# The front of an encoder kernel in another order: value chunks ahead of the compressed keys and queries

### What is the reference?

```
def even_mixer(h, w_in, q_norm, w_q_up, kv_norm, w_kv_up, w_out, ...):   # h = rmsnorm(x, ev_norm)
    z = h @ w_in
    c_q, c_kv, k_pe, qkv_b = split(z, [256, 384, 416])
    q_a = rmsnorm(c_q, q_norm) @ w_q_up
    kv  = rmsnorm(c_kv, kv_norm) @ w_kv_up          # k_nope, v_a
    k_pe = apply_rope(k_pe, cos_a, sin_a)
    o_a = mla_attention(q_nope, q_pe, k_nope, k_pe, v_a)
    q_b, k_b, v_b = qkv_b                           # rotary on q_b and k_b
    o_b = dilated_attention(q_b, k_b, v_b)
    return concatenate([o_a, o_b]) @ w_out
```

### What was edited?

Five value chunks (`vB` 0 to 4) come first, each loaded ahead of its part of x; then `ckv`, `kpe`, `cq`; then `vB` 5 and 6, `vA`, `vB` 7. ScalarE squares each input tile as soon as it has made its high part, and VectorE adds it up there. The steps of the norms hang on other slots. Core of the diff:

```
-    s = [("ckv", 0), ("ckv", 1), ("kpe", 0)] + [("cq", i) for i in range(4)] + [("vB", k) for k in range(6)]
-    s += [("vA", 0), ("vB", 6), ("vB", 7), ("A", 0), ("B", 0), ("A", 1)] + ...
+    s = [("vB", k) for k in range(5)] + [("ckv", 0), ("ckv", 1), ("kpe", 0)] + [("cq", i) for i in range(4)]
+    s += [("vB", 5), ("vB", 6), ("vA", 0), ("vB", 7)]
+    s += [("A", 0), ("B", 0), ("A", 1)] + ...
+FRONT_SPLITS = 7
-for _c in SPLIT[3:]:
+for _c in SPLIT[FRONT_SPLITS:]:
     SPLIT_AT.setdefault(_split_slot(_c), []).append(_c)
 # SyncE
             for n, (a, b) in enumerate(X_PARTS):
-                if n in (0, 2, 4):
-                    load(n // 2)
+                load(n)
                 sp.dma_start(x_all[:, a:b, :], xT[:, a:b, :]).then_inc(x_landed[n], 16)
-            for c in range(3, len(CHUNKS)):
+            for c in range(len(X_PARTS), len(CHUNKS)):
 # TensorE
                 elif phase == "vB":
+                    pe.wait_ge(xn_lo_done, i + 1)
-                if SLOTS[s] == ("vB", 2):     # rms by column: 4 matmuls
+                if SLOTS[s] == ("cq", 1):
                     pe.wait_ge(rms_done, 1)
-                if SLOTS[s] == ("vB", 2):     # sum of squares, keys
+                if SLOTS[s] == ("cq", 2):
                     pe.wait_ge(csq_done, 1)
-                if SLOTS[s] == ("vB", 3):     # sum of squares, queries
+                if SLOTS[s] == ("vB", 6):
                     pe.wait_ge(csq_done, 2)
-                if SLOTS[s] == ("cq", 1):
+                if SLOTS[s] == ("ckv", 0):
                     first_norm()
 # ScalarE
                 copy(xn_hi[:, k, :], x_all[:, k, :], gain[:, g:g + 1]).then_inc(xn_hi_done, 1)
-                if k in (3, 7):
-                    split(k // 4 + 1)
-            for k in range(KT):
+                if k < 4:
+                    split(SPLIT[k + 1])
+                if k in (5, 7):
+                    split(SPLIT[k // 2 + 3])
                 nc.scalar.activation(sq[:, k, :], x_all[:, k, :], ACT.Square).then_inc(sq_act, 1)
-                if past(s) == ("cq", 1):
+                if past(s) == ("ckv", 0):
                     root(rms[:], 3, S, "ev", DM)
-                if past(s) == ("vB", 0):
+                if past(s) == ("kpe", 0):
                     act.wait_ge(c_done, 1)
                     nc.scalar.activation(sq[:, 0, :], c_kv[:], ACT.Square).then_inc(csq_done, 1)
+                if past(s) == ("cq", 3):
                     act.wait_ge(c_done, 2)
                     nc.scalar.activation(halves(sq[:, 1, 0:2 * W], W), c_q[:], ACT.Square).then_inc(csq_done, 1)
-                if past(s) == ("vB", 2):
+                if past(s) == ("cq", 1):
                     root(sq[:, 2, :], 0, S, "kv", KVR)
-                if past(s) == ("vB", 3):
+                if past(s) == ("vB", 5):
                     root(sq[:, 3, 0:W], 2, W, "q", QR)
+                if past(s) == ("cq", 2):
                     act.wait_ge(cn_kv_done, 1)
                     copy(cn_kv_hi[:], c_kv[:]).then_inc(cn_hi_done, 1)
-                if past(s) == ("vB", 4):
+                if past(s) == ("cq", 2):
                     act.wait_ge(kpe_done, 1)
                     copy(kA[NOPE:QA]..., kpe[NOPE:QA, 0, :]...).then_inc(kpe_act, 1)
 # VectorE: xn_lo, splits and sums tile by tile as on ScalarE; then
-                if past(s) == ("cq", 1):
+                if past(s) == ("ckv", 0):
                     inverse(rms[:], "ev")
-                if past(s) == ("vB", 2):
+                if past(s) == ("cq", 0):
                     ...                       # rcol
-                if past(s) == ("vB", 0):
+                if past(s) == ("ckv", 1):
                     tt(c_kv[:], ps[:, 0, :], rms[:], mul).then_inc(c_done, 1)
+                if past(s) == ("cq", 3):
                     tt(c_q[:], halves(ps[:, 2, 0:2 * W], W), twice(rms[:, 0:W]), mul).then_inc(c_done, 1)
-                if past(s) == ("vB", 1):
+                if past(s) == ("kpe", 0):
                     ...                       # rotary key: three steps
-                if past(s) == ("vB", 2):
+                if past(s) == ("cq", 1):
                     inverse(sq[:, 2, :], "kv")
                     ...                       # c_kv scaled
-                if past(s) == ("vB", 3):
+                if past(s) == ("vB", 5):
                     inverse(sq[:, 3, 0:W], "q")
                     ...                       # cn_q, two steps
 # GpSimd
-                if past(s) == ("vB", 3):
+                if past(s) == ("cq", 2):
                     pool.wait_ge(cn_hi_done, 1)
                     low(cn_kv_lo[:], c_kv[:], cn_kv_hi[:]).then_inc(cn_lo_done, 1)
```

More of the change, by code:

```diff
@@ L64, in _slots @@
 def _slots():
-    s = [("ckv", 0), ("ckv", 1), ("kpe", 0)] + [("cq", i) for i in range(4)] + [("vB", k) for k in range(6)]
-    s += [("vA", 0), ("vB", 6), ("vB", 7), ("A", 0), ("B", 0), ("A", 1)] + [("B", i) for i in range(1, 6)] + [("A", 2)]
+    s = [("vB", k) for k in range(5)] + [("ckv", 0), ("ckv", 1), ("kpe", 0)] + [("cq", i) for i in range(4)]
+    s += [("vB", 5), ("vB", 6), ("vA", 0), ("vB", 7)]
+    s += [("A", 0), ("B", 0), ("A", 1)] + [("B", i) for i in range(1, 6)] + [("A", 2)]
     s += [("B", i) for i in range(6, 10)] + [("A", 3)] + [("B", i) for i in range(10, 16)] + [None, None]
@@ L1016, in _ @@
             act.dma_start(cst[:, 0:2 * P + NQ], consts).then_inc(cst_landed, 16)
-            split(0)
+            split(SPLIT[0])
             act.wait_ge(gain_landed, 16)
@@ L1362, in _ @@
                     op0=mul, op1=sub).then_inc(xn_lo_done, 1)
-                if k in (3, 7):
-                    split(k // 4 + 1)
-            for k in range(1, KT):
+                if k < 4:
+                    split(SPLIT[k + 1])
+                if k in (5, 7):
+                    split(SPLIT[k // 2 + 3])
+                if k == 0:
+                    continue
                 dve.wait_ge(sq_act, k + 1)
@@ L1404, in _ @@
                     split(c)
-                if past(s) == ("cq", 1):
+                if past(s) == ("ckv", 0):
                     inverse(rms[:], "ev")
-                if past(s) == ("vB", 2):
+                if past(s) == ("cq", 0):
                     dve.wait_ge(ss_done, SUM_AT["col"])
                     nc.vector.tensor_copy(rcol, ps[:, 3, 0:4]).then_inc(rcol_done, 1)
-                if past(s) == ("vB", 0):
+                if past(s) == ("ckv", 1):
                     dve.wait_ge(rms_done, 1)
+                    dve.wait_ge(chunk_used, after_chunk("ckv", 1))
                     tt(c_kv[:], ps[:, 0, :], rms[:], mul).then_inc(c_done, 1)
+                if past(s) == ("cq", 3):
                     dve.wait_ge(chunk_used, after_chunk("cq", 3))
                     tt(c_q[:], halves(ps[:, 2, 0:2 * W], W), twice(rms[:, 0:W]), mul).then_inc(c_done, 1)
-                if past(s) == ("vB", 1):
+                if past(s) == ("kpe", 0):
+                    dve.wait_ge(chunk_used, after_chunk("kpe", 0))
                     dve.wait_ge(tab_done, 1)
```

### Where does the old version spend its time?

The page is one execution under the profiler, slowest core; times in us unless marked ns, Lnnn a source line. Parts: engine busy times, 40 slices in busy tenths (PEclk is TensorE's granted clock), DMA queues, the critical chain, the costliest instruction groups (busy, mean ns, idle before and its releaser), DMA issues.

```text
span 464.0 us, 7361 instructions; the slowest of 8 cores (461.4 to 464.0 us)
## 1 busy us (share of the span) xinstructions
PE 436.4 (94%) x2762; PEld 348.7 (75%) x2762; DVE 267.5 (58%) x446; ACT 227.6 (49%) x405; POOL 61.5 (13%) x66
## 2 busy tenths in 40 slices
PE   1999999998999989899999999999989999899995
PEld 0688877776657979899999999999879994333531
DVE  1858556674554264899988885676657662312101
ACT  2833555665545355657766673565555542401201
POOL 1200503251434100060000000011100000000000
PEclk9999999999999999999999999999999999999999
DMA  7975223020134659999998778976499997999992
GB/s 192 324 237 153 69 76 118 24 68 1 45 112 153 216 163 314 323 344 330 323 359 262 245 223 265 323 238 216 169 302 326 348 355 242 316 337 343 323 326 87
DMA packets 33602, 106.61 MB, mean 230 GB/s; under 512 B 3936, under 2 KB 5728, under 8 KB 33568
## 3 DMA queue, kind: packets, MB, share of 16 engines
q1 hardware_dynamic: 32672, 104.72, 69.5%
q10 hardware_dynamic: 896, 1.44, 1.1%
HBM read 105.88 MB, written 0.26 MB: 229 GB/s over the span
## 4 chain that ended last, share of the span: by engine, by line
PE 83%; ACT 5%; DVE 4%; issue 3%; DMA 2%; POOL 1%; SPq 0%; ACTq 0%; DVEq 0%
PE ps L511 24%; PE ps L666 13%; PE ps L512 10%; PE ps L504 5%; PE ps L505 4%; PE ps L506 4%; PE ps L751 4%; PE ps L572 2%; PE ps L591 2%; DMA x_all<-in_xT 2%; PE ps L790 2%; PE ps L564 2%; ACT w_hi L886 1%; ACT sw L886 1%; PE ps L667 1%
## 5 line engine op out<-in xcount | busy, mean ns | idle before, releaser
L511 PE MATMUL ps<-xb,w_hi 128*128 128x368 f32 x240 | 70.6, 362 | 1.9 <-DVE w_lo L1162 0.9
L511 PE MATMUL ps<-xb,wf_hi 128*128 128x368 f32 x240 | 70.2, 361 | 0.7 <-DVE xb L1266 0.5
L512 PE MATMUL ps<-xb,w_lo 128*128 128x184 f32 x240 | 59.5, 248 | 0.0
L512 PE MATMUL ps<-xb,wf_lo 128*128 128x184 f32 x240 | 59.2, 247 | 0.0
L1162 DVE TENSOR_TENSOR w_lo<-w_raw,w_hi 128x512 fp32r<-128x512 f32 (+2 forms) x37 | 34.6, 941 | 22.6 <-ACT w_hi L886 22.5
L511 PEld LDWEIGHTS ps<-xb,w_hi 128*128 128x128 f32 x240 | 45.2, 188 | 2.9 <-DVE w_lo L1162 1.7
L511 PEld LDWEIGHTS ps<-xb,wf_hi 128*128 128x128 f32 x240 | 45.1, 188 | 1.4 <-DVE xb L1266 0.7
L512 PEld LDWEIGHTS ps<-xb,w_lo 128*128 128x128 f32 x240 | 45.9, 191 | 0.0
L512 PEld LDWEIGHTS ps<-xb,wf_lo 128*128 128x128 f32 x240 | 45.9, 191 | 0.0
L886 ACT ACTIVATE w_hi<-w_raw 128x512 fp32r<-128x512 f32 (+2 forms) x37 | 27.1, 741 | 13.9 <-PE ps L512 6.0
L504 PE MATMUL ps<-xn_hi,w_hi 128*128 128x512 f32 (+1 forms) x48 | 22.7, 474 | 11.0 <-DVE xn_lo L1361 10.8
(11 more groups left out here) (267 smaller groups left out, 990.9 us busy)
## 6 DMA issues: line engine op xcount, KB each, us to landing
w_early<-in_w_u SPq DMA_DIRECT2D x36, 512.0 KB, 14.6
w_early<-in_w_d SPq DMA_DIRECT2D x24, 512.0 KB, 12.0
w_raw<-in_w_u SPq DMA_DIRECT2D x19, 512.0 KB, 10.8
w_early<-in_w_c SPq DMA_DIRECT2D x12, 512.0 KB, 6.8
w_raw<-in_w_d SPq DMA_DIRECT2D x11, 512.0 KB, 9.4
w_late<-in_w_u SPq DMA_DIRECT2D x10, 512.0 KB, 16.9
w_raw<-in_w_B SPq DMA_DIRECT2D x16, 256.0 KB, 2.8
w_raw<-in_w_eo SPq DMA_DIRECT2D x8, 512.0 KB, 5.1
```

The source lines that it names most:

```text
L511: mm(halves(dst[:, 0:2 * n], n), lhs[0], pair, start=first, stop=False, skip_group_check=True)
L512: return mm(dst[:, 0:n], lhs[1], pair[:, 0, :], start=False, stop=final, skip_group_check=True)
```

### How fast was the old version?

| | us |
|---|---|
| median of 3 runs | 466.33 |
| lowest, highest | 465.89, 486.63 |
| the profiled execution's own time | 465.96 |
| its span, slowest core | 464.0 |

### What happened to the run time?

Change in run time: +5.0%.

The changed kernel takes 490.01 us (median of 5 runs, 488.93 to 507.42) against 466.87 us: 1.0498 of the time before, 95% interval 1.0475 to 1.0522. It is 23 us slower where 2 us were forecast.

A forecast was written before the change was run, and what follows sets the result against it. The prediction took TensorE, nearly always busy from the first mixer-A chunk on, to bound the kernel. From 466.3 us it took 2.3 gained at the start and added 4.6 of new wait: 468.6 us, range 465.0 to 472.0.

The forecast's parts named there:

- the front: TensorE's work up to the first mixer-A chunk, to about 59.8 us; how it is filled was taken as the question.
- a shift of the front: Beyond the first mixer-A chunk TensorE is nearly always busy, so moving that point moves the end by about as much.
- The term for the wait: Ahead of value chunk 6: ScalarE and VectorE need about 10 us, TensorE has 5.4 us of work, so 4.6 us lost.
- The gain at the start: Twelve products per input tile keep TensorE fed from 10.3 us; earlier clock rise and no gap save 2.3 us.
- 7 of 20 slow matmuls: At the start, the clock rises about 3 us earlier: 7 fewer slow matmuls of 0.19 us excess, 1.4 us saved.
- a gap of 0.9 us: TensorE's idle gap before 13.7 us at the start, claimed to go with the new order.
- the adverse case: Clock falls in the new wait, rises late at the start, copies behind vA delay mixer A: about 476 us; slower 0.03.
- The squares' sum: At the start, it moves off the path but was not on it, as TensorE did not wait there; no term.

### Why was the prediction wrong?

It forecast 468.6 us, no change by 2%, from two terms: 2.3 us gained at the start, 4.6 us lost in a new wait ahead of value chunk 6. Measured were 490.01 us. The main cause is TensorE's granted clock, which falls to 0.81 of its full speed for some 160 us on at least two cores in 14 of the 15 executions: 17 of the 23 us.

- **What it left out is the main cause.** The step that failed is that the new order changes only the length of the front, the work up to the first mixer-A chunk: the sum kept all matmuls at the pace of before and put a change of the clock under the fed start at nothing, without a reason. The granted clock fell from 1.00 to 0.81 about 6 us after TensorE had risen to its upper level (2.4 GHz), and stayed there for 160 us: matmuls 0.26 instead of 0.23 us apart, 18 us by that estimate. Repeats of the changed kernel show it without a model: executions in which any pair of neighbouring cores fell took 486.5 to 489.7 us, the one in which none fell took 472.08 us, beside 466.3 us of the kernel before. So of the 23 us some 17 are the fall and 6 the order. In the kernel before, 8 of 136 pairs of cores fell early, in the changed one 35 of 60; on the two chips that ran both, 1 of 64 and 17 of 40.
- **That a shift of the front reaches the end about whole held.** Without a fall the first matmul of mixer A starts at 61.9 to 64.6 us instead of 56.9 to 59.7, 5.5 us later on average over the eight cores, and their spans are 6.1 us longer.
- **The term for the wait was right.** The forecast had ScalarE and VectorE work through root, reciprocal, scaling, copies, split, scaling and squaring of the queries in order while TensorE ran out of work. The chain came so, and TensorE stood 4.62 us (forecast 4.6).
- **The gain at the start was mis-sized:** about 1.3 us, not 2.3. This is a remainder: with 20 idle products put into the new wait the cores that did not fall took 466.6 us against 463.3 before, which is 3.3, and 4.6 - 3.3 = 1.3. The forecast saved 7 of 20 slow matmuls and a gap of 0.9 us, both read on the slowest core. In that trace the gap is a pause of 0.54 us, and 19 matmuls take 0.55 us or longer; on the other seven cores 7 to 14 do, and in the changed kernel without a fall again 7 to 14. On average these are 11.1 before and 10.9 after, so an earlier rise saved next to nothing there.
- **The clock behind the wait was priced only in the adverse case.** The forecast named a fall of the clock in the new wait as what could make it slower, outside its sum. In the standstill the clock fell to half (0.50 granted, 1.2 GHz) in every profile that has this wait unfilled, and some matmuls behind it ran at that pace: with 20 idle products in the wait the spans are 1.5 us shorter, on another chip. With it the order's sum is 466.3 - 1.3 + 4.6 + 1.5 = 471.1 us, against 472.08 and, with the squares put back behind the splits, 471.90 us in executions without a fall. The 1.3 and the 1.5 come from spans without a fall themselves, so the sum is no independent check, and about 1 us stays open.
- **The squares' sum was rightly kept off the path:** the forecast gave its move no term, and with it back behind all input tiles the kernel took 471.90 us without a fall, with about the same share of falls (9 of 28 pairs, 10 of 24 beside it).

Why the new order falls and the old hardly does: shown is that it is the order, with the loads, splits and norm steps that hang on it, not the squares, and not which operand sits in the array (with the operands exchanged 16 of 24 pairs fell). Both early places where falls begin lie 4 to 7 us behind a rise of the clock, with the whole array at work since; counted from the later rise of the two cores of a pair it is 4.0 to 5.7 us for every fallen pair of the profiles. A rise is not needed: falls at 405 to 414 us, in profiles of two of these kernels, come 4 to 5 us after TensorE is full again behind some 3 us in which it was mostly idle, with matmuls at full pace on both sides. In the old order a rise on core 1 at 19.4 us is followed at 20.6 us by the rotary key's products, which load 64 columns (2 to 5 us behind the rise on the other cores):

```profile
18.00:20.00 2.00, 2.00 (x7) 1.52 (x7) 1.90 (x4) 2.00 (x5) 0.00 (x0) 1.00 1.05 278
20.00:24.00 4.00, 4.00 (x19) 2.46 (x18) 3.48 (x6) 3.27 (x7) 0.00 (x0) 1.00 1.03 320
```

These are windows of that core before the change, columns: stretch, its length, busy us (and instructions) of TensorE's matmuls and weight loads, VectorE, ScalarE and GpSimd, granted clock, DMA share, GB/s. The weight loads' busy time drops to 2.46 of 4 us, where the new order has 3.33. That the array's load matters is not shown. It fits one run: with half of the array in the first five chunks none of 16 pairs fell early. But with the whole array, and TensorE held until the conversions were done, none of 16 fell either, on the same chip. Both kernels keep the new wait ahead of value chunk 6 and the whole array at work behind it; no pair fell there either, though on another chip pairs of the changed kernel did, at 61 us. The changed kernel itself did not run on the chip of these two runs, and shares differ from chip to chip (18 of 20, 7 of 16, 10 of 24), so the chip alone may account for their two zeros. Against a simple rule stands, too, that the old order with an unbroken whole-array start (the key products issued four times) fell in only 7 of 40 pairs. Which ingredient tips it stays open.

The Trainium skill, in "TensorE: Matmul & The Clock Gate", Part 1, tells of a peak-current limiter that takes a whole die to 13/16 of the clock, 1.95 GHz, some 5 to 20 us after a third core has begun dense matmuls, and holds it while the load lasts. The level and the delay agree: 0.81, and in the first profile of the changed kernel 9 to 12 us behind the first matmul of the third core of the die. The rest differs, and the measurement decides: here pairs of cores fell, with the other pair of the die at 1.00, and the clock came back after 160 us into a denser stretch, 77.2 of 80 us busy at 1.00.

### What carries over to other kernels?

Before giving a busy engine more work at the start, read the granted clock as well as the gaps, and run the change more than once: here the order that filled the gaps saved about 1.3 us at the start and cost 17 us by the clock. That it was the filled gaps is not shown. When TensorE's busy time grows while its instructions stay, compare the pace of equal matmuls and the clock's row before looking for a wait. A count read on the slowest core need not hold on the others: read it on all before it goes into a sum. And where steps hang on in-order queues, walk each engine's program from the wait backwards: the wait of 4.62 us was forecast so to 0.1 us.

### What did the runs show of the hardware?

- The fall comes in pairs of neighbouring cores. Where it starts early it lasts about 160 us in the profiles (19 to 180 us, 61 to 221 us), and ends without the load ending: from 200 to 280 us all eight cores of the first profile of the changed kernel run at 1.00, with TensorE 77 to 79 and VectorE 68 to 70 of 80 us busy and DMA at 0.95 to 0.98. It can last longer: in one execution of 544.59 us (old order, key products issued four times; no profile) four cores have mean granted clocks of 0.81 to 0.83, so they must have been near 0.81 for most of it.
- Which pairs fall changes from one execution to the next of the same kernel on the same chip, and their share differs from chip to chip (18 of 20, 7 of 16 and 10 of 24 of the changed kernel); the time of the launch shows only whether any pair fell, as the slowest core is the time.
- In a standstill of 4.62 us of TensorE (3.75 us where it was at 0.81) the granted clock went to 0.50 on every core of the profiles with the new wait unfilled, and was back 3 to 7 us later. With the wait filled by 20 idle products it was 1.00 from 54 to 61 us on the two cores that had not fallen.
